# Which engine takes the low parts of the down weights in an eight-core decoder block

## The chip, the cores and the metric

The kernel runs on the 8 cores of one Trainium2 chip. Every core runs the same program on its own 128 of the 1024 tokens and no core waits for another one inside the program. The metric is the device time of one launch in microseconds, taken on the slowest core. The profile shows one execution; its page is of the slowest core, core 7.

Engine names in the profile: PE is TensorE's matmul and PEld its weight load, DVE is VectorE, ACT is ScalarE, POOL is GpSimd, SP is SyncE (here it only issues DMAs).

## What is computed

A decoder block in float32: norm, one wide input projection, indexed sparse attention beside a short gated convolution, an output projection, and then the feed-forward part, which is the one that the change touches:

```python
xn2 = rms_norm(h, norm_ffn_g[l])
up = jnp.einsum('bsd,df->bsf', xn2, w_up[l])          # 1024 -> 2 x 2816
up = causal_dwconv(up, ffn_conv_w[l])                 # three taps along the tokens
gt, val = jnp.split(up, 2, axis=-1)
h = h + jnp.einsum('bsf,fd->bsd', jax.nn.silu(gt) * val, w_down[l])   # 2816 -> 1024
return rms_norm(h, norm_final_g)
```

## The kernel before

All weights come as chunks of 128 x 1024 float32 (512 KB) through one helper on SyncE, in the order of use. There are two ways to multiply. Most products take the chunk as it lies (`w_raw`). The down products, among others, split both operands in two: ScalarE rounds a chunk to its high part (`w_hi`, L884, one cast of 128x1024), then a subtraction of raw minus high gives the low part (`w_lo`, L428, one TENSOR_TENSOR of 128x1024, written over the raw chunk), and TensorE adds three products: high by high (L507), low activations by high weights (L508), high activations by low weights (L509). So each split chunk needs, in this order, its DMA, the cast on ScalarE, and the subtraction on VectorE or GpSimd. The function `lo_engine(c)` (L100) says which of the two engines subtracts for chunk c; `low_part` (L422) issues it, and `wait_low` (L395) is TensorE's wait for it. Each engine takes the chunks that are its own in rising order, in loops called `lo_upto`.

The two stages of the feed-forward part:

- **Up stage.** 22 blocks f, each with 2 chunks of the up weights. TensorE makes `("up", f)` in one of four PSUM pairs, used in turn. VectorE then, for block f, scales it out of PSUM (`upm`, L1595; this frees the pair), and runs the three taps of the convolution for the two halves (`y`: L1604, L1607, L1611, two instructions each). Two blocks make a group g (11 groups). At the end of a group ScalarE makes silu (`sg`, L1137), VectorE the product (`uf`, L1619), ScalarE its high part (`u_hi`, L1139), VectorE its low part (`u_lo`, L1621). After `u_hi` of group g, from g = 3, ScalarE casts the down chunk g - 3 (L1142). At the end of the blocks of group g, from g = 4, VectorE takes its low parts up to down chunk g - 4 (L1613), ahead of its wait for silu. GpSimd has nothing else to do in this stage after it has scaled `gfin` (L1313): it waits for each cast in turn (L1314).
- **Down stage.** 22 down chunks, named here chunk 0 to 21. Chunks 0 to 5 are loaded during the up stage (`EARLY_DOWN = 6`), the others from its end on. They lie in 12 places, so that chunk 12 + k is loaded only once TensorE is through with chunk k (SyncE waits for that). TensorE takes the transposes for `ht` (L844), waits for the PSUM pairs of `dn_a` and `dn_c` (L846, L847: `dn_c` has the pair that `("up", 20)` had), and then goes through chunks 0 to 17 with nine matmuls each (three for each of `dn_a`, `dn_b`, `dn_c`), and through chunks 18 to 21 once for each of the three outputs. The last steps after that are a norm and the store.

In the up stage VectorE's program is fixed; so are ScalarE's casts, SyncE's DMAs and TensorE's order.

Of the kernel before, what the change touches and what calls it, by code (L numbers as in the profile page):

```python
# [54 lines left out]
C_IK = 0  # L55
C_KEY = [1, 2, 8, 9]
# [10 lines left out]
C_DN = C_UP + 2 * FT  # L67
# [19 lines left out]
EARLY_DOWN = 6  # L87
# [11 lines left out]

def lo_engine(c):  # L100

    return "dve" if c in (C_IK, C_KEY[0]) or (c >= C_DN and (c - C_DN) % 3 != 2) else "pool"


def normalised_by(hh):
# [89 lines left out]
def build(nc, xT, gain_dram, wts, consts, cbias_dram, gfin_dram, out_dram, hs_dram):  # L195
# [134 lines left out]
    with ctx:  # L330
# [64 lines left out]
        def wait_low(eng, c, first_half=False):  # L395

            who = lo_engine(c)
            eng.wait_ge(w_lo_done[who],
                        sum(1 + halved(i) for i in SPLIT if i <= c and lo_engine(i) == who) - first_half)
# [22 lines left out]
        def low_part(eng, c):  # L422

            who = {"pool": nc.gpsimd, "dve": nc.vector}[lo_engine(c)]
            s, done = SLOT[c], sum(1 + halved(i) for i in SPLIT if i < c)
            for n, b in enumerate(chunk_steps(c)):
                eng.wait_ge(w_hi_done, done + n + 1)
                who.tensor_tensor(w_lo[s][:, b], w_raw[s][:, b], w_hi[s][:, b].bitcast(f32),  # L428
                                  ALU.subtract).then_inc(w_lo_done[lo_engine(c)], 1)
# [1304 lines left out]
```

## Time and profile before

| | |
|---|---|
| Time, median of 3 runs | 377.68 us (376.91 to 392.37) |
| Time of the profiled execution | 374.92 us |
| Its span, core 7 (slowest; the cores lie at 368.9 to 373.0 us) | 373.0 us |
| PE busy | 356.8 us (96%) |
| DVE busy | 287.0 us (77%) |
| ACT busy | 156.4 us (42%) |
| POOL busy | 118.6 us (32%) |
| Low parts (L428) on DVE | 18 instructions, 30.4 us |
| Low parts (L428) on POOL | 14 instructions, 37.2 us |

The span is what the trace covers; the time of the launch is 1.92 us longer. "Idle before" of an instruction is how long its engine had nothing to do just before it, and the name behind the arrow is what ended that. An idle engine matters only where the end of the program waits for it.

### The profile page before, as it was taken

To read this page: it belongs to the slowest core of one execution; us is meant where nothing else is said; L and a number is where in the kernel's file an instruction comes from. 1 tells how busy PE (TensorE), PEld (TensorE's weight loads), DVE (VectorE), ACT (ScalarE), POOL (GpSimd) and SP (SyncE) were. 2 spreads that over 40 slices of the span, in tenths; PEclk is the share of its full clock that TensorE was granted. 3 is DMA by queue.
4 is the path that set the end of the run, shared out by engine and by line. 5 is a ranking of instruction groups with operands and counts; after the bars stand their busy time and mean duration, and the time that the engine had idled before them with its cause. 6 is when DMAs were issued, how large, how long until landed. Compare 5 with 4: busy or idle time off the path is not lost.

```text
span 373.0 us, 6295 instructions; the slowest of 8 cores (368.9 to 373.0 us)
## 1 busy us (share of the span) xinstructions
PE 356.8 (96%) x2503; PEld 328.3 (88%) x2503; DVE 287.0 (77%) x512; ACT 156.4 (42%) x236; POOL 118.6 (32%) x96
## 2 busy tenths in 40 slices
PE   7895999999999999999999999999999999999793
PEld 7683888788999999999987899999999999999683
DVE  1789174999999999999997785313876788885984
ACT  3890134764173325600177784034011123129712
POOL 0044005054799982740092000023000020204820
PEclk9999599999999999999999999999999999999998
DMA  7983101913899993333229623699999999588801
GB/s 201 332 280 113 56 3 59 304 34 67 248 353 341 333 286 154 112 114 111 91 64 292 234 80 108 184 343 324 352 322 329 344 334 332 172 278 264 302 2 57
DMA packets 22961, 77.47 MB, mean 208 GB/s; under 512 B 2706, under 2 KB 4370, under 8 KB 22804
## 3 DMA queue, kind: packets, MB, share of 16 engines
q1 hardware_dynamic: 21600, 73.64, 60.1%
q10 hardware_dynamic: 1332, 3.42, 3.5%
q8 instruction: 20, 0.33, 0.4%
q14 instruction: 9, 0.07, 0.1%
HBM read 74.16 MB, written 0.53 MB: 200 GB/s over the span
## 4 chain that ended last, share of the span: by engine, by line
PE 64%; DVE 26%; ACT 4%; DMA 3%; issue 1%; SPq 1%; DVEq 0%
PE pair L517 32%; PE pair L507 7%; PE pair L508 7%; PE pair L509 7%; DVE score L1440 5%; DVE top L1439 5%; DVE w_lo L428 4%; DMA x_in<-xT_dram 3%; DVE rank_out L1460 2%; PE pair L757 2%; PE pair L770 2%; DVE sq L1361 2%; DVE rank_out L1462 1%; PE pair L748 1%; ACT xg L899 1%
## 5 line engine op out<-in xcount | busy, mean ns | idle before, releaser
L517 PE MATMUL pair<-hg,w_raw 128*128 128x130 f32 x704 | 79.1, 274 | 0.0
L517 PEld LDWEIGHTS pair<-hg,w_raw 128*128 128x128 f32 x704 | 78.9, 190 | 0.0
L428 POOL TENSOR_TENSOR w_lo<-w_raw,w_hi 128x1024 fp32r<-128x1024 f32 x14 | 37.2, 2661 | 97.4 <-ACT w_hi L884 97.4
L517 PE MATMUL pair<-xo,w_raw 128*128 128x130 f32 (+1 forms) x576 | 66.4, 276 | 0.6 <-DMA w_raw<-wts_dram 0.6
L517 PEld LDWEIGHTS pair<-xo,w_raw 128*128 128x128 f32 x576 | 65.3, 191 | 1.3 <-DMA w_raw<-wts_dram 0.8
L1439 DVE MAX8 top<-score 128x8 f32<-128x1024 f32 x32 | 39.2, 1226 | 1.0
L1440 DVE MATCH_REPLACE8 score<-top,score 128x1024 f32<-128x1024 f32 x32 | 38.7, 1209 | 0.0
L428 DVE TENSOR_TENSOR w_lo<-w_raw,w_hi 128x1024 fp32r<-128x1024 f32 (+1 forms) x18 | 30.4, 1726 | 7.6 <-ACT w_hi L884 7.6
L884 ACT CAST w_hi<-w_raw 128x1024 fp32r<-128x1024 f32 (+1 forms) x32 | 31.8, 1021 | 7.5 <-DMA w_raw<-wts_dram 7.5
L507 PE MATMUL pair<-xg,w_hi 128*128 128x512 f32 x80 | 32.8, 410 | 2.0 <-DVE xg L1356 1.9
L509 PE MATMUL pair<-xg,w_lo 128*128 128x512 f32 x80 | 32.2, 402 | 0.0
L508 PE MATMUL pair<-xg,w_hi 128*128 128x512 f32 x80 | 32.1, 402 | 0.0
L1137 ACT ACTIVATE sg<-y 128x256 f32<-128x256 f32 x11 | 4.6, 418 | 53.2 <-DVE y L1611 53.2
L507 PE MATMUL pair<-w_hi,xg 128*128 128x448 f32 x64 | 23.5, 367 | 0.0
L507 PE MATMUL pair<-w_hi,u_hi 128*128 128x256 f32 (+1 forms) x66 | 21.6, 327 | 1.9 <-DVE w_lo L428 1.9
L508 PE MATMUL pair<-w_lo,xg 128*128 128x448 f32 x64 | 23.4, 365 | 0.0
L509 PE MATMUL pair<-w_hi,xg 128*128 128x448 f32 x64 | 23.4, 365 | 0.0
L507 PEld LDWEIGHTS pair<-xg,w_hi 128*128 128x128 f32 x80 | 15.6, 195 | 6.4 <-issue 2.2
L509 PE MATMUL pair<-w_hi,u_lo 128*128 128x256 f32 (+1 forms) x66 | 21.0, 319 | 0.0
L508 PE MATMUL pair<-w_lo,u_hi 128*128 128x256 f32 (+1 forms) x66 | 21.0, 318 | 0.0
L509 PEld LDWEIGHTS pair<-xg,w_lo 128*128 128x128 f32 x80 | 15.6, 195 | 3.5
L508 PEld LDWEIGHTS pair<-xg,w_hi 128*128 128x128 f32 x80 | 15.6, 195 | 3.1
(246 smaller groups left out, 647.0 us busy)
## 6 DMA issues: line engine op xcount, KB each, us to landing
w_raw<-wts_dram SPq DMA_DIRECT2D x128, 512.0 KB, 8.2
x_in<-xT_dram SPq DMA_DIRECT2D x8, 512.0 KB, 11.9
k_st<-k_lo ACTq DMA_DIRECT2D x8, 256.0 KB, 7.6
s_bc<-hs_dram ACTq DMA_DIRECT2D x1, 1024.0 KB, 7.5
x_res<-xT_dram SPq DMA_DIRECT2D x8, 65.0 KB, 3.0
cbias<-cbias_dram SPq DMA_DIRECT2D x1, 512.0 KB, 17.6
gfin<-gfin_dram SPq DMA_DIRECT2D x1, 512.0 KB, 10.0
out_dram<-result SPq DMA_DIRECT2D x2, 256.0 KB, 2.2
```

What stands on the lines that cost most here:

```text
L428: who.tensor_tensor(w_lo[s][:, b], w_raw[s][:, b], w_hi[s][:, b].bitcast(f32), ALU.subtract).then_inc(w_lo_done[lo_engine(c)], 1)
L507: T.matmul(out, a_hi, b_hi, start=first, stop=False)
L508: T.matmul(out, a_hi, b_lo, start=False, stop=False)
L509: return T.matmul(out, a_lo, b_hi, start=False, stop=last)
L517: last = T.matmul(out, w_raw[s][:, first_block + k], x[:, k, cols], start=k == 0, stop=k == blocks - 1)
L757: last = T.transpose(psum(name)[:, t * P:(t + 1) * P], probs[:, hh % 2, t * P:(t + 1) * P], ident)
L770: last = T.matmul(psum(name)[:, a * HALF:a * HALF + 2 * NQ], v_st[:, t, 2 * p + a].rearrange("p x d -> p (x d)"), pt[:, p % 2, t, a].rearr ...
L884: A.copy(w_hi[SLOT[n]][:, b], w_raw[SLOT[n]][:, b]).then_inc(w_hi_done, 1)
L1361: step(even_sum, V.tensor_tensor(sq[:, 0], sq[:, 0], sq[:, d - 3], ALU.add))
L1439: step(topk_step, V.max(top8[:], score[:]))
L1440: step(topk_step, V.match_replace(score[:], top8[:], score[:], TAKEN))
L1460: V.tensor_scalar(rank_out[q][:, 0:a], s_bc[:, q, 0:a], mine, None, ALU.is_ge, ALU.add, accum_out=parts[:, i, 0:1])
```

## The change

```diff
@@ lo_engine
-    return "dve" if c in (C_IK, C_KEY[0]) or (c >= C_DN and (c - C_DN) % 3 != 2) else "pool"
+    return "dve" if c in (C_IK, C_KEY[0]) or c >= C_DN + EARLY_DOWN else "pool"
```

Before, of the 22 down chunks GpSimd subtracts 2, 5, 8, 11, 14, 17 and 20, and VectorE the other fifteen. After, GpSimd subtracts 0 to 5 and VectorE 6 to 21. The chunks of the attention part keep their engine, and so do all casts, DMAs and matmuls.

GpSimd's program at its end, as a difference (w_lo_67 to w_lo_78 are the twelve places; w_lo_67 is that of chunks 0 and 12, w_lo_68 of 1 and 13, and so on to w_lo_78 of chunk 11):

```order
 L1313 TENSOR_SCALAR gfin<-gfin 128x1024
+L428 TENSOR_TENSOR w_lo_67<-w_raw_49,w_hi_79 128x1024
+L428 TENSOR_TENSOR w_lo_68<-w_raw_50,w_hi_80 128x1024
 L428 TENSOR_TENSOR w_lo_69<-w_raw_51,w_hi_81 128x1024
+L428 TENSOR_TENSOR w_lo_70<-w_raw_52,w_hi_82 128x1024
+L428 TENSOR_TENSOR w_lo_71<-w_raw_53,w_hi_83 128x1024
 L428 TENSOR_TENSOR w_lo_72<-w_raw_54,w_hi_84 128x1024
-L428 TENSOR_TENSOR w_lo_75<-w_raw_59,w_hi_87 128x1024
-L428 TENSOR_TENSOR w_lo_78<-w_raw_65,w_hi_90 128x1024
-L428 TENSOR_TENSOR w_lo_69<-w_raw_51,w_hi_81 128x1024
-L428 TENSOR_TENSOR w_lo_72<-w_raw_54,w_hi_84 128x1024
-L428 TENSOR_TENSOR w_lo_75<-w_raw_59,w_hi_87 128x1024
```

Four subtractions (chunks 0, 1, 3, 4) came to GpSimd, and five (8, 11, 14, 17, 20) left it; none stands behind that of chunk 5 any more.

VectorE's program in the down stage, from behind chunk 6 (w_lo_73) and the last `u_lo` on, as a difference:

```order
 L428 TENSOR_TENSOR w_lo_74<-w_raw_57,w_hi_86 128x1024
+L428 TENSOR_TENSOR w_lo_75<-w_raw_59,w_hi_87 128x1024
 L428 TENSOR_TENSOR w_lo_76<-w_raw_61,w_hi_88 128x1024
 L428 TENSOR_TENSOR w_lo_77<-w_raw_63,w_hi_89 128x1024
+L428 TENSOR_TENSOR w_lo_78<-w_raw_65,w_hi_90 128x1024
 L428 TENSOR_TENSOR w_lo_67<-w_raw_49,w_hi_79 128x1024
 L428 TENSOR_TENSOR w_lo_68<-w_raw_50,w_hi_80 128x1024
+L428 TENSOR_TENSOR w_lo_69<-w_raw_51,w_hi_81 128x1024
 L428 TENSOR_TENSOR w_lo_70<-w_raw_52,w_hi_82 128x1024
 L428 TENSOR_TENSOR w_lo_71<-w_raw_53,w_hi_83 128x1024
+L428 TENSOR_TENSOR w_lo_72<-w_raw_54,w_hi_84 128x1024
```

It has the five that left GpSimd between the ten that it had. VectorE's four subtractions of the up stage (chunks 0, 1, 3, 4, one each at the end of groups 4, 5, 7 and 8) are gone from it; that of chunk 6 in group 10 stays.

## Rows read from the trace of the kernel before

**Rows 1.** The page's chain that ended last, shares of the span.
```profile
PE 64%; DVE 26%; ACT 4%; DMA 3%; issue 1%; SPq 1%; DVEq 0%
```

**Rows 2.** The chain in order of time: start us, length us, what.
```profile
257.28 75.19 PE pair L517 x672
...
341.50 12.63 DVE w_lo L428 x4
354.13 0.04 issue
354.18 0.50 PE pair L507
```

**Rows 3.** Waits, 332 to 373 us: engine, line, released by: us, times, longest.
```profile
PEld pair L507 <- DVE w_lo L428: 2.5, 3, 1.8
```

**Rows 4.** Timeline, down stage, PEld and PE: start, length, what [idle before].
```profile
336.22 0.39 PE L507 MATMUL pair<-w_hi,u_hi 128*128 128x512 f32 x1
337.62 0.39 PE L507 MATMUL pair<-w_hi,u_hi 128*128 128x512 f32 x1
...
350.85 0.19 PEld L507 LDWEIGHTS pair<-w_hi,u_hi 128*128 128x128 f32 x1 [0.49 <-DVE w_lo L428]
354.18 0.19 PEld L507 LDWEIGHTS pair<-w_hi,u_hi 128*128 128x128 f32 x1 [1.84 <-DVE w_lo L428]
358.66 0.19 PEld L507 LDWEIGHTS pair<-w_hi,u_hi 128*128 128x128 f32 x1 [0.20 <-DVE w_lo L428]
```

**Rows 5.** Timeline, down stage, the low parts on VectorE and on GpSimd.
```profile
334.41 1.22 DVE L428 TENSOR_TENSOR w_lo<-w_raw,w_hi 128x1024 fp32r<-128x1024 f32 x1
344.01 6.79 DVE L428 TENSOR_TENSOR w_lo<-w_raw,w_hi 128x1024 fp32r<-128x1024 f32 x2
347.38 6.75 DVE L428 TENSOR_TENSOR w_lo<-w_raw,w_hi 128x1024 fp32r<-128x1024 f32 x2
...
343.44 2.92 POOL L428 TENSOR_TENSOR w_lo<-w_raw,w_hi 128x1024 fp32r<-128x1024 f32 x1 [0.43 <-ACT w_hi L884]
346.33 3.38 POOL L428 TENSOR_TENSOR w_lo<-w_raw,w_hi 128x1024 fp32r<-128x1024 f32 x1
```

**Rows 6.** Timeline, ScalarE from the last up group on.
```profile
336.00 0.41 ACT L1139 CAST u_hi<-uf 128x256 fp32r<-128x256 f32 x1 [1.05 <-DVE uf L1619]
339.47 7.71 ACT L884 CAST w_hi<-w_raw 128x1024 fp32r<-128x1024 f32 x8
354.92 1.06 ACT L884 CAST w_hi<-w_raw 128x1024 fp32r<-128x1024 f32 x1 [0.20 <-DMA w_raw<-wts_dram]
```

**Rows 7.** Timeline, up stage, a group with a GpSimd subtraction (chunk 2).
```profile
300.51 1.04 ACT L884 CAST w_hi<-w_raw 128x1024 fp32r<-128x1024 f32 x1
300.98 0.42 DVE L1595 TENSOR_TENSOR upm<-pair,r 128x260 f32<-128x260 f32 x1
301.44 2.63 DVE L1604 TENSOR_SCALAR y<-upm,const 128x128 f32<-128x128 f32 x2
301.64 2.35 POOL L428 TENSOR_TENSOR w_lo<-w_raw,w_hi 128x1024 fp32r<-128x1024 f32 x1 [40.30 <-ACT w_hi L884]
305.04 0.41 DVE L1595 TENSOR_TENSOR upm<-pair,r 128x260 f32<-128x260 f32 x1
```

**Rows 8.** Timeline, up stage, the group after it, with VectorE's own (chunk 3).
```profile
308.75 0.42 DVE L1595 TENSOR_TENSOR upm<-pair,r 128x260 f32<-128x260 f32 x1
309.21 0.48 DVE L1604 TENSOR_SCALAR y<-upm,const 128x128 f32<-128x128 f32 x2
312.93 1.22 DVE L428 TENSOR_TENSOR w_lo<-w_raw,w_hi 128x1024 fp32r<-128x1024 f32 x1
315.30 0.42 DVE L1595 TENSOR_TENSOR upm<-pair,r 128x260 f32<-128x260 f32 x1
```

**Rows 9.** Timeline, VectorE, the first scaling of groups 4, 9 and 10, and the last.
```profile
286.10 0.42 DVE L1595 TENSOR_TENSOR upm<-pair,r 128x260 f32<-128x260 f32 x1
...
322.46 0.42 DVE L1595 TENSOR_TENSOR upm<-pair,r 128x260 f32<-128x260 f32 x1
330.23 0.42 DVE L1595 TENSOR_TENSOR upm<-pair,r 128x260 f32<-128x260 f32 x1
332.50 0.43 DVE L1595 TENSOR_TENSOR upm<-pair,r 128x260 f32<-128x260 f32 x1 [0.28 <-PE pair L517]
```

**Rows 10.** Timeline, TensorE at the first down matmul.
```profile
332.87 0.49 PE L507 MATMUL pair<-w_hi,u_hi 128*128 128x512 f32 x1
```

## The prediction, before the changed kernel was run

> **What bounds the kernel now.** I began with the page's chain that ended last, which says that the end of the program hangs on TensorE for 64% and on VectorE for 26% of the span [rows 1]. The chain in order of time then shows where VectorE's share lies in the feed-forward part. Through the up stage it is TensorE without a break: 75.19 us for 672 matmuls, which is 21 of the 22 blocks with 32 each, so 3.58 us a block and 7.16 us a group of two. In the down stage it is four low parts on VectorE in a row, 12.63 us, so 3.16 us each, and then TensorE again [rows 2]. The reader should stop at that number, because a low part on VectorE takes 1.22 us elsewhere [rows 5].
>
> The waits say what this costs. TensorE's weight load waits three times for VectorE's low parts, 2.5 us in all [rows 3]. The timeline has the three: 0.49 us ahead of chunk 12, 1.84 us ahead of chunk 13 and 0.20 us ahead of chunk 16 [rows 4]. Otherwise a chunk takes TensorE 1.40 us (336.22 to 337.62).
>
> Why VectorE is late is in the timeline of the low parts. Two of them take 6.79 us and the next two 6.75 us, 3.4 us each, and in just this stretch GpSimd works on its own, at 2.92 and 3.38 us each where one in the up stage takes 2.35 us [rows 5, 7]. So the two engines take turns: one of VectorE and one of GpSimd together every 3.4 us or so, hence 1.7 us a chunk, against the 1.40 us of TensorE. Two engines are slower here than VectorE alone with 1.22 us a chunk would be.
>
> **The change part by part: the down stage.** GpSimd's five subtractions go, and VectorE takes all. What VectorE gets is 1.22 us a chunk, what TensorE takes is 1.40 us, and what ScalarE's casts give is one in 0.96 us (7.71 us for 8) [rows 4 to 6]. From then on no low part is late once the first one, chunk 8, is in time. TensorE comes to it five chunks after the one at 337.62, at 344.6; its cast ends at 340.5, and VectorE would end at 341.7. The three waits of 2.53 us go. Behind the wait at 354.18 the first matmul also took 0.50 us [rows 2] instead of 0.39 [rows 4], so I count 0.1 us more: **-2.6 us**, from -2.5 to -2.8.
>
> Behind this, what is late next? The casts of the last chunks wait for DMAs, since chunk 12 + k is loaded only after TensorE has left chunk k. The last cast ends at 355.98 [rows 6], its subtraction then by 357.2. TensorE comes to chunk 18 at 337.62 + 15 x 1.40 = 358.6 and to chunk 21 about 2 us later. These DMAs hang on TensorE's chunks 0 to 9, all ahead of the first wait, so they start as now. No wait there.
>
> **The up stage.** VectorE loses four subtractions of 1.22 us (4.9 us of work), at the end of groups 4, 5, 7 and 8. Each lay mostly in the time in which ScalarE makes silu, so it was partly hidden. GpSimd gets them, and so it has six in a row of groups where it had two. This is not free for VectorE. In the group of chunk 2 the two L1604 instructions took 2.63 us, beside 0.48 us in the next group, with GpSimd's 2.35 us inside them [rows 7, 8]: VectorE stood for 2.15 us. The start of GpSimd's work is tied to VectorE's own chain (product, `u_hi`, cast, subtraction), 0.66 us after the group's first scaling, so I expect it to hit the same instruction in each of the six groups.
>
> What a stall does to a group is read off the starts of the scaling. With it, from 300.98 to 308.75, and again from 322.46 to 330.23: 7.77 us [rows 7, 8, 9]. With VectorE's own subtraction: 308.75 to 315.30, 6.55 us [rows 8]. TensorE needs 7.16 us. Today a group of 7.77 is followed by one in which VectorE catches up. After the change there are six in a row: group 4 starts at 286.10, and group 10 then at 286.10 + 6 x 7.77 = 332.72, not at 330.23 [rows 9]. TensorE does not feel the growing lag (3.8 us at the end) while it stays under three blocks, 10.7 us, as it has four PSUM pairs. But the first down matmul waits for the pair of block 20 (`dn_c`), whose scaling would end at 332.72 + 0.42 = 333.14, and it starts now at 332.87 [rows 10]. With the hand-over: **+0.3 us**.
>
> ScalarE's part moves with it. In group 10 VectorE now waits for TensorE's last block (0.28 us [rows 9]); after, it will not, so its chain is 2.2 us late, and so are the last `u_hi` (336.00) and the cast of chunk 8 (339.47, ends 340.5) [rows 6]. Chunk 8 is then done at 340.5 + 2.2 + 1.22 = 343.9 and TensorE wants it at 344.6 + 0.3 = 344.9. One microsecond is left, and later chunks gain on TensorE. Chunks 6 and 7 have more room; chunks 0 to 5 are done far ahead.
>
> The sum is -2.6 + 0.3 = **-2.3 us**: 370.7 us of span instead of 373.0, and 372.6 us instead of the 374.92 of the profiled execution. The median of the three runs, 377.68, is 2.8 us above that execution, and I put the same difference on it: **375.4 us**, 0.6% less.
>
> A rule of the Trainium skill speaks against the up stage's half (SBUF — State Buffer, section "SBUF: two separate sides"): the second port is held by VectorE or GpSimd for a whole instruction, and the loser is blocked, not slowed. By this rule, work moved to GpSimd is paid for by VectorE in full, which gives the second rival below. The trace agrees with the blocking itself (0.48 us became 2.63 us).
>
> The stall per group is the one cost that I can only bound, since six in a row do not occur before. Below: if GpSimd hit nothing, the lag would be none and the sum -2.6 us. Above: GpSimd's longest subtraction, taking turns with VectorE, is 3.38 us instead of 2.35 [rows 5]. With 1.03 us more in each of six groups, the first down matmul comes 6.2 us later still. I take 2.15 us, as both groups that have it show the same 7.77 us.
>
> **The rivals.**
>
> - *Slower: the lag eats the gain.* The place is the pair of block 20 at the first down matmul. Each further 0.1 us per stall comes out as 0.6 us there. From 2.3 us more, that is 2.53 us a stall instead of 2.15, nothing is left of the gain; at the upper bound the sum is -2.3 + 6.2 = +3.9 us, 381.6 us. For it: a GpSimd instruction that has to wait for VectorE itself gets longer. Against it: the two cases in the up stage agree to the hundredth. Chance 0.12, somewhere between 377.7 and 381.6.
> - *Each stall is the whole of GpSimd's instruction.* 2.35 us instead of 2.15 where GpSimd starts just ahead of a VectorE instruction and not within one: six times 0.2 us more, 1.2 us, sum -1.1 us, 376.6 us. For it: by 10 to 20 ns more or less, GpSimd would start ahead of L1604's second instruction and not beside it. Against it: the same two cases. Chance 0.08. This is what the named page's rule, taken by itself, would give.
> - *The lag does not build up.* If VectorE's instruction comes first and GpSimd waits, or if the stalls hide in VectorE's waits for TensorE, the sum is -2.6 to -2.8 us: 375.0. Chance 0.12.
> - *The stall moves to the casts.* With one microsecond of room at chunk 8, a later table load or a late DMA makes VectorE, always behind ScalarE now, the one that TensorE waits for again, from chunk 8 on. Price: what goes beyond the room, up to some 1.5 us with the lag as above: 376.0 to 377. For it: the last casts do wait for DMAs today. Against it: those waits lie after chunk 15, where VectorE would have several microseconds in hand. Chance 0.1.
> - *The change does not do what it says* is out: the programs of both engines show it.
>
> **How the numbers follow.** The forecast has 0.58. Its own range is 374.9 to 376.6 for the sum (-2.8 to -1.1). Beside that stands what three runs leave open; two of them lie at 376.91 and 377.68. I take 373.3 to 378.0 as the range, which takes in all rivals but the first, and of that one its low end. A change of 2% (7.6 us), about what a measurement of this kernel can tell from no change, is beyond every case: the gain is at most the 2.8 us that TensorE waits, and the upper bound of the loss is 3.9 us. So faster by over 2% gets 0.02, within 2% gets 0.95, slower by over 2% gets 0.03.
>
> **What would show it.** In the changed kernel's profile TensorE should have no wait for a low part in the down stage, and every one of the 16 on VectorE should take 1.2 us. The two L1604 instructions should take 2.63 us in six groups, each group 7.77 us from scaling to scaling, and group 10 should start near 332.7. The first down matmul should come near 333.2 and the last should end 2.3 us earlier than now. The prediction is wrong if that first matmul comes over a microsecond later than before, if a low part is still waited for, or if TensorE waits in the up stage.

## The result and the profile after

| | before | after |
|---|---|---|
| Median time | 377.33 us | 375.78 us |
| Runs (lowest to highest) | 22 (374.06 to 412.7 us) | 22 (372.23 to 421.9 us) |
| Ratio, 95% interval | | 0.994 (0.9918 to 0.9963) |
| Span of the profiled execution, slowest core | 373.0 us (core 7) | 374.4 us (core 0) |

In 9 of the 22 runs before and in 10 of the 22 after, the cores of one die or of both had a lower granted clock and the run took over 388 us; the ratio leaves these runs out and the medians above do not, so that 375.78 us lies so near to the forecast is in part luck. The changed kernel is 0.6% faster, 0.8% to 0.4% by the interval, where 0.6% (375.4 us) was forecast.

The span of the one profiled execution went the other way, by 1.4 us. Before reading anything into that, one has to ask where on the time axis it arose. The chain in order of time of the changed kernel (core 0):

```profile
261.36 75.18 PE pair L517 x672
336.54 0.66 PE pair L844 x6
337.29 0.47 PE pair L507
```

The 672 up matmuls take 75.18 us as in [rows 2], but they begin at 261.36 instead of 257.28. The 4 us arose ahead of everything that the change touches. About 1.5 us of it is seen in the attention part: TensorE waited there 1.86 us on core 0, and 1.8 us behind that its granted clock fell to one half for 3.5 us (the column behind POOL busy), in which nine matmuls came 0.37 us apart instead of 0.20.

```profile
154.87 0.64 PE L726 MATMUL pair<-const,hp 16*128 16x16 f32 x8 [1.86 <-ACT hp L1036]
156.70:160.20 3.50, 3.50 (x12) 3.09 (x11) 3.40 (x6) 3.17 (x6) 3.25 (x4) 0.51 0.00 0
```

The start of the up stage (its first matmul) differs that much from core to core and from one execution to the next: it lies between 249.5 and 253.3 us on the eight cores before, between 250.1 and 257.4 after. So I compare from the first up matmul to the end: 119.7 us on core 7 before (373.0 less 253.3), 117.0 us on core 0 after (374.4 less 257.4), 2.7 us less. All comparisons of traces below are made from there.

**The down stage.** The chain's summary on the page answers to [rows 1]:

```profile
PE 80%; DMA 8%; DVE 6%; ACT 3%; issue 1%; SPq 1%; DVEq 0%
```

VectorE's share fell from 26% to 6%, but most of that is not the work of the change. In the chain before, the low parts (L428) have 4% of the span (the 12.63 us of [rows 2]), and those are gone. The rest lies in the attention part, where the chain of core 7 goes through VectorE from 84 to 150 us and that of core 0 mostly through TensorE and two weight DMAs; the program there is the same. So the shares alone don't show the gain, and one has to look at the waits of the down stage. From 332 us on (engine, line, released by: us, times, longest) they are these, where [rows 3] had 2.5 us:

```profile
DVE w_lo L428 <- ACT w_hi L884: 2.5, 2, 1.9
ACT w_hi L884 <- DMA w_raw<-wts_dram: 0.8, 4, 0.3
PEld pair L507 <- issue: 0.3, 1, 0.3
```

No line has TensorE waiting for a low part. VectorE waits for ScalarE's casts twice, as it did before (3.4 us then), and nobody waits for that. The low parts themselves, as the tile's answer has them from 285 us on (duration min/median/max in ns, first and last start):

```profile
L428 DVE TENSOR_TENSOR w_lo<-w_raw,w_hi x16: 1214/1218/1225, 340.6 to 361.5; 128x1024 fp32r<-128x1024 f32 x16
L428 POOL TENSOR_TENSOR w_lo<-w_raw,w_hi x6: 2352/2354/2359, 290.8 to 329.7; 128x1024 fp32r<-128x1024 f32 x6
```

and in the timeline of VectorE, where [rows 5] had 3.4 us a piece:

```profile
343.56 1.22 DVE L428 TENSOR_TENSOR w_lo<-w_raw,w_hi 128x1024 fp32r<-128x1024 f32 x1 [0.53 <-ACT w_hi L884]
346.70 15.98 DVE L428 TENSOR_TENSOR w_lo<-w_raw,w_hi 128x1024 fp32r<-128x1024 f32 x14 [1.93 <-ACT w_hi L884]
```

All sixteen take 1.2 us, fourteen of them in a row in 15.98 us (1.14 us each). The down matmuls from first to last take 31.5 us on all eight cores, where they took 34.2 to 34.5 us on six cores before and 33.3 us on two.

**The up stage.** Group 9 and the start of group 10 on core 0, to be held against [rows 7]:

```profile
328.53 1.04 ACT L884 CAST w_hi<-w_raw 128x1024 fp32r<-128x1024 f32 x1
329.00 0.42 DVE L1595 TENSOR_TENSOR upm<-pair,r 128x260 f32<-128x260 f32 x1
329.46 2.63 DVE L1604 TENSOR_SCALAR y<-upm,const 128x128 f32<-128x128 f32 x2
329.65 2.35 POOL L428 TENSOR_TENSOR w_lo<-w_raw,w_hi 128x1024 fp32r<-128x1024 f32 x1 [5.41 <-ACT w_hi L884]
333.06 0.41 DVE L1595 TENSOR_TENSOR upm<-pair,r 128x260 f32<-128x260 f32 x1
336.76 0.42 DVE L1595 TENSOR_TENSOR upm<-pair,r 128x260 f32<-128x260 f32 x1
```

The stall is the same to the hundredth, 2.63 us at the same instruction, and the group takes 7.76 us from 329.00 to 336.76. TensorE's last up matmul ends at 336.54. The scaling of block 20, which began 2.2 us ahead of that end before, now begins 0.2 us behind it and ends at 337.18, and the weight load of the first down matmul follows:

```profile
337.26 0.19 PEld L507 LDWEIGHTS pair<-w_hi,u_hi 128*128 128x128 f32 x1 [0.30 <-issue]
```

The profile calls this wait "issue". Its place suggests what it is: it ends 0.08 us behind the scaling that frees the pair of `dn_c`. The spare work in the up stage, below, tests this. From the end of the last up matmul to the first down matmul it is now 0.72 to 0.75 us on the eight cores, 0.41 us on all of them before.

### The profile page after: what moved, and what is told of

Its sections match the earlier page's. It is cut to its first block, busy times and chain, and to the rows that moved or that the text cites. A ratio compares the mean times of both kernels' runs of the same rounds, so it can differ in the third digit from the quotient of the medians.

```text
span 374.4 us, 6295 instructions; the slowest of 8 cores (367.1 to 374.4 us)
## 1 busy us (share of the span) xinstructions
PE 358.1 (96%) x2503; PEld 330.1 (88%) x2503; DVE 284.7 (76%) x513; ACT 155.8 (42%) x236; POOL 113.7 (30%) x95
## 3 DMA queue, kind: packets, MB, share of 16 engines
q10 hardware_dynamic: 1332, 3.42, 3.4%
## 4 chain that ended last, share of the span: by engine, by line
PE 80%; DMA 8%; DVE 6%; ACT 3%; issue 1%; SPq 1%; DVEq 0%
PE pair L517 40%; PE pair L507 10%; PE pair L509 10%; PE pair L508 9%; DMA w_raw<-wts_dram 5%; DMA x_in<-xT_dram 3%; PE pair L757 2%; PE pair L770 2%; DVE sq L1361 2%; PE pair L748 1%; ACT xg L899 1%; PE pair L629 1%; PE pair L746 1%; PE pair L631 1%; PE pair L571 1%
## 5 line engine op out<-in xcount | busy, mean ns | idle before, releaser
L428 POOL TENSOR_TENSOR w_lo<-w_raw,w_hi 128x1024 fp32r<-128x1024 f32 x13 | 32.1, 2473 | 76.0 <-ACT w_hi L884 76.0
L507 PE MATMUL pair<-xg,w_hi 128*128 128x512 f32 x80 | 32.7, 409 | 2.4 <-DVE xg L1356 2.3
L884 ACT CAST w_hi<-w_raw 128x1024 fp32r<-128x1024 f32 (+1 forms) x32 | 31.6, 1020 | 7.7 <-DMA w_raw<-wts_dram 7.6
L508 PE MATMUL pair<-xg,w_hi 128*128 128x512 f32 x80 | 32.2, 402 | 0.0
L509 PE MATMUL pair<-xg,w_lo 128*128 128x512 f32 x80 | 32.1, 402 | 0.0
L428 DVE TENSOR_TENSOR w_lo<-w_raw,w_hi 128x1024 fp32r<-128x1024 f32 (+1 forms) x19 | 20.9, 1163 | 6.7 <-ACT w_hi L884 6.7
L507 PE MATMUL pair<-w_hi,xg 128*128 128x448 f32 x64 | 24.1, 377 | 0.0
L1604 DVE TENSOR_SCALAR y<-upm,const 128x128 f32<-128x128 f32 x44 | 23.5, 577 | 0.8
L509 PE MATMUL pair<-w_hi,xg 128*128 128x448 f32 x64 | 24.0, 375 | 0.0
L508 PE MATMUL pair<-w_lo,xg 128*128 128x448 f32 x64 | 24.0, 375 | 0.0
L507 PEld LDWEIGHTS pair<-xg,w_hi 128*128 128x128 f32 x80 | 15.6, 195 | 6.7 <-DVE xg L1356 1.8
L507 PE MATMUL pair<-w_hi,u_hi 128*128 128x256 f32 (+1 forms) x66 | 21.1, 320 | 0.1
L509 PE MATMUL pair<-w_hi,u_lo 128*128 128x256 f32 (+1 forms) x66 | 21.1, 319 | 0.0
L508 PE MATMUL pair<-w_lo,u_hi 128*128 128x256 f32 (+1 forms) x66 | 20.9, 317 | 0.0
L509 PEld LDWEIGHTS pair<-xg,w_lo 128*128 128x128 f32 x80 | 15.6, 195 | 3.4
```

Of the source, the lines that this page charges most:

```text
L507: T.matmul(out, a_hi, b_hi, start=first, stop=False)
L508: T.matmul(out, a_hi, b_lo, start=False, stop=False)
L509: return T.matmul(out, a_lo, b_hi, start=False, stop=last)
L884: A.copy(w_hi[SLOT[n]][:, b], w_raw[SLOT[n]][:, b]).then_inc(w_hi_done, 1)
L1604: V.tensor_scalar(dst[:, m], src[:, m, 2:NQ], tap(m, 2), None, ALU.mult).then_inc(tap2_done, 1)
```

## Experiments

The theory: a subtraction on GpSimd stops VectorE for about 2.2 us wherever VectorE wants to work beside it. In the down stage TensorE felt this, so taking GpSimd out gains some 3 us; in the up stage six of them in a row make VectorE late, of which 0.3 us reaches TensorE. The rivals: the gain comes from the 4.9 us of work taken off VectorE in the up stage; TensorE waited for GpSimd's own late results and not for a slowed VectorE; the 0.3 us at the first down matmul has nothing to do with the lag. All kernels of the first four ran on one chip beside the kernel before, those of the last three on one chip too.

What the traces of all eight cores give, in us:

| kernel | last up to first down matmul | down matmuls, first to last | first up matmul to the end, slowest core | ratio to before |
|---|---|---|---|---|
| before | 0.41 | 33.3 to 34.5 | 119.7 | 1 |
| changed | 0.72 to 0.75 | 31.5 | 117.0 | 0.994 |
| down half alone | 0.41 | 31.5 to 31.6 | 116.8 | 0.9939 |
| up half alone | 0.71 to 0.76 | 35.9 to 36.5 | 121.9 | 1.0076 |
| all on VectorE | 0.41 | 31.5 to 31.6 | 116.7 | 0.9924 |
| five on GpSimd | 0.41 | 31.5 to 31.6 | 116.9 | 0.9907 |
| spare work, down | 0.72 to 0.75 | 37.8 | 123.4 | 1.0116 |
| spare work, up | 5.2 | 32.9 to 34.3 | 124.0 | 1.0114 |

### The down half alone

```diff
-    return "dve" if c in (C_IK, C_KEY[0]) or c >= C_DN + EARLY_DOWN else "pool"
+    return "dve" if c in (C_IK, C_KEY[0]) or (c >= C_DN and c - C_DN not in (2, 5)) else "pool"
```

> Only the down stage's half of the change: GpSimd keeps chunks 2 and 5 in the up stage as before, VectorE takes the other twenty. Theory (each GpSimd subtraction blocks VectorE for about 2.2 us; in the down stage that makes TensorE wait, in the up stage six in a row make VectorE 3.8 us late, of which 0.3 us comes through at the first down matmul): no wait for a low part, down matmuls from first to last in 31.5 us as in the changed kernel (34.5 before), and the first down matmul 0.41 us behind the last up matmul as before, not 0.75. Time 2.6 to 3.0 us under before, 0.3 us under the changed kernel. Rival (the up half of the change brings part of the gain, since it takes 4.9 us of work off VectorE): slower than the changed kernel, by up to 1 us.

Measured: 373.62 us against 376.23 (ratio 0.9939, interval 0.9916 to 0.9962). The first down matmul comes 0.41 us behind the last up matmul, the down matmuls take 31.5 to 31.6 us, and TensorE waits for no low part. So the whole gain is in the down half. Against the changed kernel the traces have 0.3 us less up to the last down matmul (111.1 against 111.4 us from the first up matmul), all of it at the first down matmul; what follows, the norm and the store, scatters by some 0.2 us, and the two ratios can't tell so little.

### The up half alone

```diff
-    return "dve" if c in (C_IK, C_KEY[0]) or c >= C_DN + EARLY_DOWN else "pool"
+    return "dve" if c in (C_IK, C_KEY[0]) or (c >= C_DN + EARLY_DOWN and (c - C_DN) % 3 != 2) else "pool"
```

> Only the up stage's half: GpSimd takes chunks 0 to 5 and, as before, 8, 11, 14, 17 and 20; VectorE the rest. Theory: the first down matmul 0.75 us behind the last up matmul (0.41 before), the last u_lo and the cast of chunk 8 about 2.2 us later than before, and the turns of the two engines behind that too, so that the waits of TensorE in the down stage grow from 2.5 us to 4 to 4.5 us. Time 1.5 to 2.3 us over before. Rival (the two halves are independent): only the 0.3 us at the first down matmul, time 0.3 us over before.

Measured: 378.41 us, ratio 1.0076 (1.0051 to 1.0102), so slower by 2.9 us (1.9 to 3.8). TensorE's waits from 330 us on, slowest core (1):

```profile
PEld pair L507 <- DVE w_lo L428: 4.4, 4, 1.9
PEld pair L507 <- issue: 0.3, 1, 0.3
PEld pair L507 <- POOL w_lo L428: 0.2, 1, 0.2
```

The 2.2 us of the traces (121.9 less 119.7) lie within the 1.5 to 2.3 us expected, the 2.9 us of the ratio above it. The two halves are not independent. The lag of VectorE, 2.4 us at group 10, costs 0.3 us at the first down matmul; but as long as GpSimd and VectorE take turns in the down stage, it comes out of their part too, and the waits for low parts grow from 2.5 to 4.6 us. Taken alone, this half of the change is a loss. The down half hides all of it but the 0.3 us.

### All low parts of the down weights on VectorE

```diff
-    return "dve" if c in (C_IK, C_KEY[0]) or c >= C_DN + EARLY_DOWN else "pool"
+    return "dve" if c in (C_IK, C_KEY[0]) or c >= C_DN else "pool"
```

> All 22 low parts of the down weights on VectorE, none on GpSimd. Theory: no L1604 pair takes 2.63 us any more, every up group with its own subtraction takes VectorE 6.55 to 7.16 us, the first down matmul comes 0.41 us behind the last up matmul, down matmuls in 31.5 us. Time 2.6 to 3.0 us under before, equal to the down half alone. Rival (VectorE is short of time in the up stage and needs GpSimd's help): groups over 7.16 us, first down matmul more than 0.75 us behind.

Measured: 372.80 us, ratio 0.9924 (0.9895 to 0.9953). VectorE's part of a group is short enough: the scaling of block 20 begins 2.84 us ahead of TensorE's last up matmul on every core, further ahead than before (2.24). The waits on TensorE from 330 us on, slowest core (4), are VectorE's for it and not the other way round:

```profile
DVE total L1632 <- PE pair L509: 4.7, 1, 4.7
DVE upm L1595 <- PE pair L517: 0.9, 1, 0.9
```

VectorE does not need GpSimd's help in the up stage. From the second group with a low part of its own on, a group takes it 7.16 us, TensorE's own pace, and 0.9 us of that it waits for TensorE. The first such group takes 7.73 us, which is more than expected: VectorE falls 0.6 us back there once, and not again.

### The changed kernel again

No edit.

> The changed kernel once more beside the others, on their chip. Every theory: 2 to 2.7 us under before. It serves to tell 0.3 us between it and the two kernels above, by the distances within the traces rather than by the times.

Measured: 373.70 us, ratio 0.9938 (0.9916 to 0.9961), the same as the first time. The distances in its trace repeat those of the first (0.72 to 0.75 us, 31.5 to 31.6 us); the first up matmul lies at 250.5 to 254.9 us this time.

### Spare work on GpSimd in the down stage

```diff
             lo_upto(N_CHUNKS)
+            flat = upm[:].rearrange("p a b c d -> p (a b c d)")[:, 0:D]
+            for n, c in enumerate(range(C_DN + 8, N_CHUNKS, 3)):
+                if n:
+                    pool.wait_ge(spare_done, n)
+                pool.wait_ge(w_hi_done, sum(1 + halved(i) for i in SPLIT if i <= c))
+                G.tensor_tensor(flat, flat, flat, ALU.subtract).then_inc(spare_done, 1)
```

> The changed kernel, and beside it GpSimd does five subtractions of the same size (128x1024 float32) on a spent tile, started by the casts of chunks 8, 11, 14, 17 and 20 as its own were before. Nobody needs what they give. Theory (GpSimd blocks VectorE's instructions): VectorE's low parts take 3.4 us again where GpSimd works, with all sixteen on VectorE its chunks 8 to 21 need some 14 x 1.14 + 5 x 2.2 = 27 us and end near 7 us too late; TensorE waits for them, time 5 to 8 us over the changed kernel. Rival (TensorE waited because GpSimd's own results came late): nothing changes, time as the changed kernel.

Measured: 379.97 us against 375.87, ratio 1.0116 (1.0081 to 1.015). That is 1.8% or 6.6 us over the changed kernel by the two ratios, and 6.4 us by the traces (123.4 less 117.0). The added code moves the lines: L428, L507, L508 and L884 are L429, L508, L509 and L885 in the rows of this run and the next. (The trace also shows that of the unshifted lines L508 reads the low weights and L509 the low activations in the down stage; the description of the kernel has these two the other way round.) GpSimd's spare instructions and two of VectorE's low parts among them, slowest core (2):

```profile
343.29 11.43 POOL L1321 TENSOR_TENSOR upm<-upm 128x1024 f32<-128x1024 f32 x4 [14.75 <-ACT w_hi L885]
356.19 2.50 POOL L1321 TENSOR_TENSOR upm<-upm 128x1024 f32<-128x1024 f32 x1 [1.47 <-ACT w_hi L885]
344.39 5.75 DVE L429 TENSOR_TENSOR w_lo<-w_raw,w_hi 128x1024 fp32r<-128x1024 f32 x2
```

and what TensorE waits for:

```profile
PEld pair L508 <- DVE w_lo L429: 6.1, 6, 1.4
```

Nobody waits for what GpSimd computes here, and still TensorE stands for 6.1 us, for VectorE. This decides against the rival: it is the work beside VectorE that costs, not the lateness of GpSimd's results. The three chunks that TensorE waited for in the kernel before, 12, 13 and 16, were VectorE's too. The size of a stall was expected too high: a low part took 2.9 us beside this work, not 3.4. Five stalls of 1.7 us make VectorE 8.5 us later at chunk 21, where it had 2.4 us of room in the changed kernel (low part done at 362.7 us, TensorE there at 365.1); the other 6.1 us are TensorE's wait.

### Spare work on GpSimd in the up stage

```diff
+            for n, c in enumerate(range(C_DN, C_DN + EARLY_DOWN)):
+                if n:
+                    pool.wait_ge(spare_done, n)
+                pool.wait_ge(w_hi_done, sum(1 + halved(i) for i in SPLIT if i <= c))
+                G.tensor_tensor(probs[:, 0, 0:HALF], probs[:, 0, 0:HALF], probs[:, 0, 0:HALF],
+                                ALU.subtract).then_inc(spare_done, 1)
+                lo_upto(c)
             lo_upto(N_CHUNKS)
```

> The changed kernel with a subtraction of half size (128x512) on a spent tile ahead of each of GpSimd's six in the up stage. Nobody needs what they give. Theory (the stall adds up group by group and comes through at the pair of block 20): VectorE's groups 4 to 9 take about 8.9 instead of 7.77 us, group 10 starts about 7 us later against TensorE's last up matmul than in the changed kernel, the first down matmul comes about 7.5 us behind the last up matmul instead of 0.75, with no wait of TensorE inside the up stage, and the time is 6 to 7 us over the changed kernel. Rival (the lag is hidden, the 0.3 us at the first down matmul has another cause): first down matmul 0.75 us behind as in the changed kernel, time the same within 1 us.

Measured: 380.60 us, ratio 1.0114 (1.0086 to 1.0141), 1.8% or 6.6 us over the changed kernel by the ratios, 7.0 us by the traces (124.0 less 117.0). The total is about as expected, its parts are not. A group, slowest core (5):

```profile
296.87 0.48 DVE L1612 TENSOR_SCALAR y<-upm,const 128x128 f32<-128x128 f32 x2
297.13 1.12 POOL L1319 TENSOR_TENSOR probs<-probs 128x512 f32<-128x512 f32 x1 [5.27 <-ACT w_hi L885]
297.27 3.49 DVE L1615 SCALAR_TENSOR_TENSOR y<-upm,const,y 128x128 f32<-128x128 f32 x2
298.21 2.40 POOL L429 TENSOR_TENSOR w_lo<-w_raw,w_hi 128x1024 fp32r<-128x1024 f32 x1
```

Here the stall is at the next instructions (3.49 us for two that take 0.61 otherwise), 2.9 us, and a group takes 8.5 us, not 8.9. The scaling of block 20 begins 4.7 us behind the last up matmul instead of 0.2, and the first down matmul comes 5.2 us behind it, where 7.5 was expected:

```profile
334.05 0.82 PE L845 MATMUL pair<-const,h 128*128 128x128 f32 x6
339.41 0.76 PE L508 MATMUL pair<-w_hi,u_hi 128*128 128x512 f32 x1 [4.54 <-issue]
339.97 0.63 PE L509 MATMUL pair<-w_lo,u_hi 128*128 128x512 f32 x1
```

So the lag does go through the pair of block 20, and one for one: 4.5 us more of lag, 4.5 us more of wait (5.2 less 0.7), while the up matmuls still take 79.15 us on every core. The other 2.5 us lie behind it, in the down stage (34.0 us on this core instead of 31.5), and were not expected: the windows of this core have the granted clock in the column behind POOL busy.

```profile
331.00:333.50 2.50, 2.50 (x25) 2.50 (x24) 2.50 (x4) 0.00 (x0) 2.40 (x2) 1.00 1.02 415
339.50:343.50 4.00, 4.00 (x15) 3.62 (x16) 3.96 (x14) 0.42 (x1) 0.00 (x0) 0.50 0.02 6
```

TensorE stands for 4.5 us, its granted clock falls meanwhile, and it starts again at the lower of its two levels (0.50, 1.2 GHz). On all eight cores the down matmuls take 32.9 to 34.3 us instead of 31.5.

### Five chunks on GpSimd

```diff
-    return "dve" if c in (C_IK, C_KEY[0]) or c >= C_DN + EARLY_DOWN else "pool"
+    return "dve" if c in (C_IK, C_KEY[0]) or c >= C_DN + EARLY_DOWN - 1 else "pool"
```

> Chunks 0 to 4 on GpSimd, 5 to 21 on VectorE: one stall less, the last one. Theory: group 9 takes VectorE 7.16 us or less instead of 7.77 and starts 3.2 us late, so group 10 starts under 3 us behind TensorE's block 20, its scaling ends ahead of the last up matmul, and the first down matmul comes 0.41 us behind it as before. Down matmuls 31.5 us. Time 2.6 to 3.0 us under before. Rival (the 0.3 us belongs to the change as such): 0.75 us behind.

Measured: 372.45 us against 375.87, ratio 0.9907 (0.9884 to 0.9929). With one stall less the scaling of block 20 begins 1.4 us ahead of the end of the last up matmul (333.74 us on core 1), and the first down matmul is back at 0.41 us.

```profile
332.35 0.42 DVE L1595 TENSOR_TENSOR upm<-pair,r 128x260 f32<-128x260 f32 x1
334.15 0.48 PE L507 MATMUL pair<-w_hi,u_hi 128*128 128x512 f32 x1
```

The 0.3 us belongs to the sixth stall in a row, not to the change as such. This kernel, the one with all on VectorE and the down half alone have the same distances in their traces up to the last down matmul, 0.3 us under the changed kernel; their three intervals overlap, so I can't rank them by time. All three beat the kernel before. That they beat the changed kernel is shown by the traces alone.

## Why the prediction was right, point by point

- **What bounds the down stage: right.** Two engines that take turns are slower than one. GpSimd's work in the down stage cost TensorE its waits, by stopping VectorE; shown by the spare work, which brings them back with no result that anyone needs.
- **-2.6 us for the down stage: the right mechanism, sized too low.** It measured -3.0 us on the core that the sum was made for (core 7: 34.5 to 31.5 us), even above the upper end of the 2.5 to 2.8 us that I had allowed. The three waits in [rows 4] are 2.53 us. I had added 0.1 us for one matmul behind a wait. That term was the one sized too low: the first matmul takes 0.50 us instead of 0.39 or 0.40 at each of the chunks 10, 12, 13 and 16, so it is 0.4 us. At chunk 10 the profile lists no wait, but its low part ends at 347.45 us (344.01 + 3.44) and its first matmul starts 0.06 us later:

```profile
347.51 0.50 PE L507 MATMUL pair<-w_hi,u_hi 128*128 128x512 f32 x1
```

After, every chunk from the third to the eighteenth takes 1.40 us. With these terms the 2.53 us come to 3.0. Two cores of eight gained only 1.8 us, having waited less before; they were not the slowest.
- **+0.3 us for the up stage: right, in the mechanism and the size.** Six stalls, each of 2.63 us for the two L1604 (2.62 to 2.65 on all cores), 7.76 to 7.77 us a group; the scaling of block 20 2.45 us later against TensorE (2.49 forecast); first down matmul 0.31 to 0.34 us later.
- **The room at chunk 8: right.** Low part done at 347.92 us on core 0 (346.70 + 1.22), TensorE there at 349.0: 1.1 us, where 1.0 was forecast. The up half alone shows what this room is worth: where the engines take turns behind chunk 8, the same lag costs 2.0 us in the down stage (36.5 us against 34.5).
- **The last casts: right that nobody waits, wrong in when the low parts end.** ScalarE waits 0.8 us for four DMAs with nobody behind. But the last low part ends 26.2 us behind the last up matmul (362.7 less 336.5), where 24.7 was forecast (357.2 less 332.5): from chunk 8 on VectorE works without a pause at 1.14 us a chunk, and it is its own late start that sets its end, not the last cast. TensorE comes to chunk 21 2.4 us after that, so it cost nothing.
- **A reading of [rows 5] that was not right.** The two rows of 6.79 and 6.75 us are not two pairs one after the other: the first runs to 350.80 us and the second starts at 347.38, so they share the low part of chunk 12. The three instructions take 3.44, 3.42 and 3.40 us, and the 3.4 us each stands.
- **The sum: -2.7 us by the traces, -2.3 us by the ratio** (0.6% of 377.3), -2.3 us forecast. The interval of the ratio is -1.4 to -3.1 us, so that the ratio meets the forecast to the tenth is luck; the traces show that the down stage was undersized by 0.4 us.
- **The rivals.** The lag did not eat the gain: the stall stayed at 2.15 us in each of the six. It was not the whole 2.35 us either, since GpSimd starts within VectorE's pair of instructions. That the lag doesn't build up is wrong. That the stall moves to the casts is wrong for the changed kernel, but the room was one microsecond, no more.

The Trainium skill (SBUF — State Buffer, section "SBUF: two separate sides") says that whichever of VectorE and GpSimd starts first gets the shared port for its whole instruction and the other is blocked. The trace agrees with the blocking: the stalls are 2.15 us (of GpSimd's 2.35), 2.2 us (low part beside low part, 3.4 instead of 1.2) and 2.9 us (two GpSimd instructions).

## What to carry to other kernels

Before sharing a queue of equal work between VectorE and GpSimd, read the durations of both where they overlap: if VectorE's go from 1.2 to 3.4 us there, the helper costs more than it does, and one engine alone at 1.2 us a piece beats the 1.4 us that the consumer takes. Where the helper is kept, a stall per round that is longer than the slack per round adds up over the rounds; multiply it by their number and look for the first place where the consumer needs the lagging engine, usually a buffer at the change of stage. And test the two halves of such a change apart: here one is worth 3 us, and the other is a loss of 2.2 us (traces) to 2.9 us (ratio) by itself and of 0.3 us beside the first.

## What was not expected of the hardware

- TensorE's granted clock after a pause: 0.50 after 4.5 us idle, for 3.0 to 5.9 us of work on the eight cores of the experiment, but 1.00 throughout the down stage of the kernel before, which had a pause of 1.84 us. A pause of about that length does not always leave the clock alone: on core 0 of the changed kernel it fell 1.8 us behind the 1.86 us pause in the attention part. In the experiment the first chunk took 3.40 us (339.41 to 342.81) instead of the changed kernel's 1.84 us (337.29 to 339.13), and the down stage 1.4 to 2.8 us more than its 31.5 us. What it takes was not tried.
- A GpSimd subtraction of the same size with one tile as both inputs (the spare work, 2.5 to 2.9 us in turns with VectorE) made VectorE's low part 2.9 us, where the one with two tiles makes it 3.4 us.
